# Memory attention computed by token tiles with the norm root inside the exponential, the norm weight row loaded in thirds, and a new order of the work

## The chip, the cores and the metric

The kernel runs on the 8 cores of one Trainium2 chip; each core computes one of the 8 batch elements, and nothing is exchanged between cores. The metric is the device time of the slowest core in microseconds (us), smaller is better.

## The reference, cut to what matters

One layer with D = 1024, 2048 tokens per core and three sub-layers, each of the form x = x + rmsnorm(f(rmsnorm(x))):

```
x = x + rmsnorm(concat(rmsnorm(fox), rmsnorm(chunked)) @ w_out, g_mix_post)     # token mixing, 8 + 8 heads of 64
h = rmsnorm(x, g_mem_pre);  mem_n = rmsnorm(mem, g_mem_kv)                       # 256 memory tokens, 4 heads of 256
p = softmax((h @ w_mq)_head . (mem_n @ w_mk)_head / 16)                          # over the 256 memory tokens
x = x + rmsnorm((p @ (mem_n @ w_mv)_head) @ w_mo, g_mem_post)
h = rmsnorm(x, g_ff_pre)
x = x + rmsnorm(relu(h @ w_ff1)**2 @ w_ff2, g_ff_post)                           # w_ff1 1024 x 4096
```

rmsnorm(x, g) = x * rsqrt(mean(x*x) + 1e-6) * g. The forget gate adds a running sum over the tokens of log sigmoid(h @ w_gate + b) to the logits of the first 8 heads.

## The kernel before, in words

The tokens are cut into 4 blocks I = 0 to 3 of 512, and a block into 4 tiles t of 128. For each block the kernel does the input projections (`pj`), attention (`sa` scores, exponential and masks, `sb` the product with V, `nm` the division), the output projection (`op`, site "mix"), the memory attention, its output projection (`op`, site "mem"), then `f1` (32 units, each a 128-wide stripe of the hidden layer for 512 tokens) and `f2` (32 units) and `fo` (the last norm and the residual).

**Sites.** I call a site the border of two sub-layers. At the site "mem" the sum of squares of x (ScalarE, `xa`, L907), its root (ScalarE, Ln L909 and Exp L911), the scaling of x by the root to bf16 (VectorE, `xb`, L1116), eight transposes into one PSUM bank (TensorE, `tr`, L686) and the copy out of PSUM (VectorE, L1128, L1130) follow each other for each token tile; the site "ff" is the same with the gain in the copy. Ahead of a site `op` gives for each tile two halves of 512 columns: the sum of squares of each half (ScalarE, L985), the product with the norm's weight row `gbc` (VectorE, L1264), the sum of the two halves' squares (VectorE, L1266), its root (ScalarE, L997 and L999) and the addition to x in two halves (VectorE, `ob`, L1278).

**Memory attention.** The memory's keys and values are folded into w_mq and w_mo once, in block 0 (`kk`, `vk`, `kw`, `vw`), spilled to DRAM as folded_k and folded_v, and read back for every block. Unit `q` (L835) computes the logits with memory tokens on the partitions and all 512 tokens of the block as columns: 8 units of 8 matmuls, each of which waits for the transposes of all four token tiles. ScalarE takes exp(logit / 16) (L1006). Unit `mn` (L843), one a head, sums over the partitions with a matrix of ones on TensorE (2 matmuls of 512 columns), takes Ln and Exp(-x) of the sum on ScalarE (L1012, L1014) and multiplies on VectorE (L1288, two of 512 columns). `op` of the site "mem" waits for a head's result before the matmuls that use it, so its first token tile needs all four heads of all 512 tokens.

**Gate sums.** `cs` (L734) sums the log gates with 8 fp32 matmuls of 8 columns a block.

**Weights.** POOL's DMA queue loads 1 MB slabs (bf16 in SBUF, from fp32 in DRAM) into 5 buffers, each as soon as the last matmul of the slab before it in that buffer has run. In the last block three more buffers are taken from dead tensors.

**The row `gbc`.** It is 128 partitions by 1024 fp32, holds one norm weight at a time and is loaded by SP's queue: g_mix_post for `op` mix, then g_mem_post, then g_ff_post. In program order of SP the load of g_mix_post for block I+1 stands behind the four stores of block I, each of which waits for its `fo`.

**The order.** Each engine runs its own instructions in the order of one list. `schedule()` (L258) forms that list from streams, one letter for each kind of unit, and the string `ORDER` (L30) says which stream comes next: S is a batch of four `sa`, V a batch of four `sb`, n `nm`, o `op`, b `ob`, X Z T are `xa`, `xb`, `tr` of the sites mem and ff, x z t those of the sites ahead, q d are `q` and `mn`, f F `f1` and `f2`, r `fo`, K, p and Q projections, k l m w the folding. So the attention of block J = I + 1 lies between the units of block I in a mix that the string fixes.

## Time and profile before

| | us |
|---|---|
| median of 3 runs | 1106.59 (1101.54 to 1108.14) |
| span of the profiled execution, slowest core (core 2) | 1100.4 |
| the eight cores' spans | 1091.8 to 1100.4 |
| TensorE busy in it | 1001.7 (91%) |
| TensorE idle | 98.7 |
| ScalarE busy | 593.8 (54%) |
| VectorE busy | 538.0 (49%) |

The profile gives the span of its execution, from the first to the last instruction; what lies around the span is not profiled. The fastest of the three timed runs is 1.1 us above the span and the median 6.2 us. PE is TensorE, PEld its weight loads, DVE VectorE, ACT ScalarE, POOL GpSimd, SP the queue of SyncE.

### The profile page before, as it was taken

Reading aid. Unit: us, or ns where it says so; the run is one execution under the profiler, and the core shown is the slowest. Engines: PE = TensorE matmul, PEld = TensorE weight load, DVE = VectorE, ACT = ScalarE, POOL = GpSimd, SP = SyncE. Lnnn points to the kernel's source line nnn. Section 1 sums busy time; section 2 is a strip of 40 time slices with the busy share of each in tenths; the row PEclk is TensorE's granted clock in tenths of the full one; section 3 lists DMA queues with packets and bytes.
Section 4 is the critical chain, followed back from the end, with each engine's and each line's share of the span. In section 5 each row is a group of like instructions: output and inputs, shape, how many; then the busy total and the mean of one; then the engine's idle time right before and its main releaser. Section 6 shows DMA issues by size and latency. Waiting matters only on the chain.

```text
span 1100.4 us, 23410 instructions; the slowest of 8 cores (1091.8 to 1100.4 us)
## 1 busy us (share of the span) xinstructions
PE 1001.7 (91%) x7682; PEld 599.3 (54%) x7776; DVE 538.0 (49%) x1216; ACT 593.8 (54%) x1442; POOL 94.4 (9%) x133
## 2 busy tenths in 40 slices
PE   4898888897999999898799999889889999999996
PEld 2344554444546776344455587544444577564685
DVE  3356646557764113537775311454666543475213
ACT  3345357687763454567676355666866633544211
POOL 2000010011000011000001001000100101010000
PEclk9999999998999999999899999999989999999998
DMA  9995997797987978783887677856487798989931
GB/s 156 193 179 95 199 157 128 230 157 123 147 123 115 151 115 155 235 177 52 151 138 120 114 138 107 188 192 136 66 187 119 132 197 204 153 119 202 171 66 77
DMA packets 91044, 161.24 MB, mean 147 GB/s; under 512 B 7600, under 2 KB 74416, under 8 KB 84656
## 3 DMA queue, kind: packets, MB, share of 16 engines
q0 software_dynamic: 79504, 121.66, 69.1%
q1 hardware_dynamic: 10992, 37.75, 10.6%
q8 instruction: 67, 1.10, 0.4%
q10 hardware_dynamic: 432, 0.32, 0.1%
q14 instruction: 49, 0.40, 0.1%
HBM read 252.01 MB, written 12.58 MB: 240 GB/s over the span
## 4 chain that ended last, share of the span: by engine, by line
PE 72%; ACT 10%; issue 6%; DVE 5%; DMA 5%; ACTq 0%; POOL 0%; DVEq 0%; SPq 0%; POOLq 0%
PE bank L676 47%; PE bank L870 19%; PE bank L804 4%; ACT pt L965 3%; DMA wsl<-w_in 2%; ACT arena L907 2%; DMA gbc<-g_mix_post 1%; PE bank L686 1%; ACT yn L974 1%; DMA folded_k<-arena 1%; ACT junk L985 1%; DVE xres L1278 1%; DMA arena<-x 1%; ACT arena L965 1%; ACT f32p L1019 1%
## 5 line engine op out<-in xcount | busy, mean ns | idle before, releaser
L676 PE MATMUL bank<-actT,wsl 128*128 128x512 bf16 x1551 | 360.1, 383 | 15.6 <-DMA wsl<-w_in 3.1
L676 PEld LDWEIGHTS bank<-actT,wsl 128*128 128x128 bf16 x1600 | 152.1, 99 | 198.3 <-issue 33.4
L965 ACT ACTIVATE pt<-bank,biasI 128x512 bf16<-128x512 f32 (+3 forms) x288 | 158.9, 635 | 68.5 <-PE bank L676 68.2
L870 PE MATMUL bank<-wsl,arena 128*128 128x256 bf16 x1600 | 182.7, 273 | 0.0
L676 PE MATMUL bank<-wsl,actT 128*128 128x512 bf16 x736 | 174.2, 384 | 8.9 <-DVE arena L1264 2.7
L870 PEld LDWEIGHTS bank<-wsl,arena 128*128 128x128 bf16 x1600 | 153.8, 98 | 31.3 <-issue 11.5
L676 PEld LDWEIGHTS bank<-wsl,actT 128*128 128x128 bf16 x768 | 72.7, 99 | 96.1 <-issue 20.7
L1019 ACT ACTIVATE f32p<-bank 128x512 f32<-128x512 f32 x128 | 76.6, 600 | 89.8 <-PE bank L676 87.2
L1295 DVE TENSOR_TENSOR arena<-f32p 128x512 bf16<-128x512 f32 x128 | 87.9, 691 | 72.7 <-ACT f32p L1019 71.8
L965 ACT ACTIVATE pt<-bank,small 128x128 bf16<-128x128 f32 (+3 forms) x192 | 85.3, 530 | 10.3 <-PE bank L676 8.6
L1361 POOL DMA_DIRECT2D wsl<-w_ff x54 | 39.9, 740 | 419.0 <-PE bank L676 339.1
L1030 ACT ACTIVATE junk<-bank 128x256 bf16<-128x256 f32 x64 | 24.1, 385 | 76.7 <-PE bank L870 76.5
L686 PE MATMUL bank<-cbf,arena 128*128 128x128 bf16 x336 | 28.3, 233 | 40.3 <-DVE arena L1116 32.8
L985 ACT ACTIVATE junk<-bank 128x512 bf16<-128x512 f32 x64 | 38.4, 599 | 35.8 <-PE bank L676 34.9
L1218 DVE TENSOR_TENSOR pt<-pt,cbf 128x128 bf16<-128x128 bf16 x192 | 37.4, 221 | 38.8 <-ACT pt L965 36.2
L676 PE MATMUL bank<-qz,fkT 64*128 64x512 bf16 (+3 forms) x320 | 48.2, 352 | 6.1 <-DVE arena L1264 3.9
L1264 DVE TENSOR_TENSOR arena<-bank,gbc 128x512 f32<-128x512 f32 x48 | 32.4, 687 | 40.5 <-ACT junk L985 25.1
L804 PE MATMUL bank<-fv,pt 128*128 128x65 bf16 x1008 | 45.5, 193 | 6.5 <-ACT pt L965 3.4
L686 PEld LDWEIGHTS bank<-cbf,arena 128*128 128x128 bf16 x336 | 22.8, 104 | 52.1 <-issue 48.8
L804 PEld LDWEIGHTS bank<-fv,pt 128*128 128x128 bf16 x1008 | 41.3, 97 | 18.0 <-issue 9.8
L1312 DVE TENSOR_TENSOR actT<-bank,gbc 128x512 f32<-128x512 f32 x16 | 11.1, 692 | 71.2 <-ACT junk L1030 71.1
L1130 DVE TENSOR_TENSOR actT<-bank,small 128x1024 bf16<-128x1024 bf16 x32 | 38.9, 1217 | 2.8 <-PE bank L686 2.7
(152 smaller groups left out, 1064.2 us busy)
## 6 DMA issues: line engine op xcount, KB each, us to landing
wsl<-w_ff POOLq DMA_DIRECT2D x54, 1024.0 KB, 11.1
wsl<-w_in POOLq DMA_DIRECT2D x16, 1024.0 KB, 11.3
arena<-x SPq DMA_DIRECT2D x16, 512.0 KB, 7.8
wsl<-w_out POOLq DMA_DIRECT2D x8, 1024.0 KB, 11.6
wsl<-folded_k POOLq DMA_DIRECT2D x8, 1024.0 KB, 7.5
wsl<-folded_v POOLq DMA_DIRECT2D x8, 1024.0 KB, 7.4
xres<-x SPq DMA_DIRECT2D x12, 512.0 KB, 9.5
out<-xres SPq DMA_DIRECT2D x12, 512.0 KB, 5.8
```

What stands on the lines that cost most here:

```text
L676: inst = eng.matmul(out, lhsT=l, rhs=r, start=(first and i == 0), stop=(last and i == len(pairs) - 1))
L686: inst = eng.transpose(b[:, c, :], xn[:, c * 128:(c + 1) * 128], ident_bf)
L804: inst = eng.matmul(O[:, t * VW:t * VW + 65], lhsT=pt_of(u)[:, t * 128:(t + 1) * 128], rhs=vt[:, 2 * m + e, 0:65], start=(j == first and t ...
L870: inst = eng.matmul(b[:, c0:c0 + 256], lhsT=arena[:, kg * 16 + i, t * 128:(t + 1) * 128], rhs=wt[:, i, :], start=(opens and i == 0), stop= ...
L965: eng.activation(out=pt_of(u)[:, n0:n1], in_=bank_of(u)[:, n0:n1], func=AF.Exp, bias=bias, scale=1.0).then_inc(s["ac_ex"], 1)
L985: eng.activation(out=junk[:], in_=bank_of(u)[:, :], func=AF.Square, accum_out=post_col(site, t, h)).then_inc(s["ac_ps"], 1)
L1019: eng.activation(out=rl[:], in_=bank_of(u)[:, :], func=AF.Relu).then_inc(s["ac_rl"], 1)
L1130: eng.tensor_tensor(out=dst[:, :, t * 128:(t + 1) * 128], in0=b, in1=gb, op=ALU.mult).then_inc(s["dv_tr"], 1)
L1218: inst = eng.tensor_tensor(out=P[:, c0:c0 + w], in0=P[:, c0:c0 + w], in1=mk, op=ALU.mult)
L1264: eng.tensor_tensor(out=tmp, in0=bank_of(u)[:, :], in1=row[:, h * 512:(h + 1) * 512], op=ALU.mult).then_inc(s["dv_pg"], 1)
L1295: eng.tensor_tensor(out=arena[:, f, :], in0=rl[:], in1=rl[:], op=ALU.mult).then_inc(s["dv_f1"], 1)
L1361: eng.dma_start(out=slab_buf(key), in_=slab_src(key)).then_inc(slab_sem(key)[0], 16)
```

## The change

In words: (1) the site mem no longer scales x: `xb` is a copy to bf16, and the root is the per-partition scale of the exponential. (2) The logits have tokens on the partitions: 8 units `sc(t, h)` of 8 matmuls with 512 columns (2 heads by 256 memory tokens); each waits for its own token tile alone. ScalarE takes two exponentials of 256 columns with a running sum each; `pn` on VectorE takes 4 reciprocals in one instruction and scales 4 stripes of 256 columns in place; `pt` transposes the tile in 8 transposes, and ScalarE copies 1024 columns out of PSUM. `op` mem waits for its own tile alone. (3) The site ff scales x by the root of the site mem, not by its own; since relu(c h)**2 = c**2 relu(h)**2 the norm behind takes c out, and `ff_eps` (3 instructions on VectorE a tile) corrects the 1e-6 in it; Ln and Exp of `xa` ff are gone. (4) The sum of the halves' squares is gone from behind the second half: the first half's goes into the bias of Ln. (5) `gbc` is loaded in three parts (columns 0 to 511, 512 to 767, 768 to 1023) with a semaphore each; for the next block parts 0 and 1 are loaded ahead of the stores, part 2 behind the first store. (6) `cs` uses 2 fp32 matmuls of 32 columns. (7) Waits for the reuse of buffers are written out (`store_free`, in `tr`, `op`, `f1`, `f2`). (8) `ORDER` is another string.

```diff
@@ parts of ORDER: the sites of block 1, between the last f2 of block 0 and the first f1 of block 1
-rKrKVSoooboKVSXZboKTXoZboTXZoVSbKTXKVnSZKQTKqqVSdqqVSqdqVSdqqVSdVSoobVnSooXZbooTXZbVSoTXZVSoQbyTXZyTVSYf
+rnoSrVQVroooSQYbSZXVoboTZbKXoZoTVXbdqqSqTqdVDSqqDSxdZXVQonoVxTobZDSoXbSVToZVSoTSbZVzqSVXdqSQVDtTnVzoSobZVSKTSVyztXxf
@@ front_beats
-    for hm in range(8):
-        beats.append((1.0, [("q", I, hm)] + ([("mn", I, hm // 2 - 1)] if hm in (2, 4, 6) else [])))
-    beats.append((0.6, [("mn", I, 3)]))
+    for t in range(4):
+        beats.append((1.0, [("sc", I, t, 0), ("sc", I, t, 1), ("pn", I, t), ("pt", I, t)]))
@@ pe_program, cs
-            for t in range(4):
-                mm(b[:, 16 * t:16 * t + 8], [(tri_f, fl[:, t, :])])
-                inst = mm(b[:, 16 * t + 8:16 * t + 16], [(ones_f, fl[:, t, :])])
+            sums = b[:, 0:64].rearrange("p (t x) -> p t x", x=16)
+            mm(sums[:, :, 0:8], [(tri_f, fl[:, :, :])])
+            inst = mm(sums[:, :, 8:16], [(ones_f, fl[:, :, :])])
@@ pe_program, op
-                    pe.wait_ge(s["dv_mo"], n["dv_mo", (I, k // 2)])
+                    pe.wait_ge(s["ac_mo"], n["ac_mo", (I, t)])
@@ pe_program, q and mn become sc and ptr
+        def sc(u):
+            _, I, t, h = u
+            pe.wait_ge(s["dv_tr"], n["dv_tr", ("mem", I, t)])
+            mm(b[:, :], [(h2T[I][:, k, t * 128:(t + 1) * 128], wt[:, k, :]) for k in range(8)]).then_inc(s["pe_sc"], 1)
+        def ptr(u):
+            pe.wait_ge(s["dv_pn"], n["dv_pn", (I, t)])
+            for k in range(8):
+                inst = eng.transpose(b[:, k, :], mem_p(I, t)[:, k * 128:(k + 1) * 128], ident_bf)
@@ act_program, xa at mem and ff
+                inst = eng.activation(out=junk[:], in_=src, func=AF.Square, accum_out=c)
+                if site == "ff":
+                    inst.then_inc(s["ac_xr"], 1)
+                    return
@@ act_program, ob, sc, ptr
-            chain(eng.activation(out=post_col(site, t, 3), in_=post_col(site, t, 2), func=AF.Ln, bias=EPS, scale=1.0 / D))
+            chain(eng.activation(out=post_col(site, t, 3), in_=post_col(site, t, 1), func=AF.Ln, bias=post_col(site, t, 2), scale=1.0 / D))
+            for e in range(2):
+                inst = eng.activation(out=mem_p(I, t)[:, c0:c0 + 256], in_=bank_of(u)[:, e * 256:(e + 1) * 256], func=AF.Exp,
+                                      scale=xn_col(("mem", I, t), 2), accum_out=den_col(t, 2 * h + e))
+            eng.copy(out=oT[I][:, :, t * 128:(t + 1) * 128],
+                     in_=bank_of(u)[:].bitcast(BF16).rearrange("p (c q) -> p c q", c=8)).then_inc(s["ac_mo"], 1)
@@ dve_program, xb, pn, ff_eps
+                if site == "mem":
+                    eng.tensor_copy(out=xnp(site, I, t), in_=norm_src(site, I, t)).then_inc(s["dv_xn"], 1)
+                    return
+                dve.wait_ge(s["ac_xr"], n["ac_xr", ("mem", I, t)])
+            chain(eng.reciprocal(out=rdn_col(t, 0, 4), in_=den_col(t, 0, 4)))
+            for hd in range(4):
+                part = mem_p(I, t)[:, hd * 256:(hd + 1) * 256]
+                inst = eng.tensor_scalar(out=part, in0=part, scalar1=rdn_col(t, hd), scalar2=None, op0=ALU.mult)
+            chain(eng.tensor_scalar(out=v, in0=c, scalar1=1.0 / D, scalar2=EPS, op0=ALU.mult, op1=ALU.add))
+            chain(eng.tensor_scalar(out=w, in0=v, scalar1=root, scalar2=root, op0=ALU.mult, op1=ALU.mult))
+            eng.scalar_tensor_tensor(out=fe_col(I, t), in0=w, scalar=EPS, in1=w, op0=ALU.mult, op1=ALU.mult).then_inc(s["dv_fe"], 1)
@@ sp_program
+            row = g_mix_post_d if I + 2 < NSB else g_ff_post_d
+            if I + 1 < NSB:
+                for part in range(2):
+                    sp.wait_ge(s["dv_fg"], n["dv_fg", (I, part + 1, 2)])
+                    load_gbc(row, part)
             for t in range(4):
                 sp.wait_ge(s["dv_fo"], n["dv_fo", (I, t)])
                 eng.dma_start(out=out_d[rows, :], in_=xr(I, t)).then_inc(d[f"st{t}"], 16)
-            if I + 1 < NSB:
-                sp.wait_ge(s["dv_fg"], n["dv_fg", (I, 3, 2)])
-                load_gbc("mix", g_mix_post_d) if I + 2 < NSB else load_gbc("ff", g_ff_post_d)
+                if t == 0 and I + 1 < NSB:
+                    sp.wait_ge(s["dv_fg"], n["dv_fg", (I, 3, 2)])
+                    load_gbc(row, 2)
```

In both strings the letters that lie between the marks can be counted: between the last f2 of block 0 and the first f1 of block 1 the string before has 8 K, 2 Q and 13 S, the new one 2 K, 4 Q and 15 S. For block 2 it is 8 K, 3 Q and 17 S before, and 3 K, 4 Q and 20 S in the new one. In block 0, from the last w to the first o of the site mem, the string before has 5 q, 1 Q, 5 V and 5 S; the new one has 5 q, 1 T, 2 D, 1 V and 2 S. Between the first and the last f of blocks 0, 1 and 2 stand 14, 12 and 15 S before, and 9, 5 and 9 in the new one, which has 10 and 9 K there in blocks 0 and 1, where the string before has none. In the new string D is `pt`, d is `pn` and q is `sc`.

## Rows read from the trace of the kernel before

**Rows 1.** The page: engines' busy time and the granted clock over 40 slices.

```profile
PE 1001.7 (91%) x7682; PEld 599.3 (54%) x7776; DVE 538.0 (49%) x1216; ACT 593.8 (54%) x1442; POOL 94.4 (9%) x133
...
PEclk9999999998999999999899999999989999999998
```

**Rows 2.** Windows, thirds: start:end, length, busy us (instructions), clock, DMA share, GB/s.

```profile
0.00:80.00 80.00, 58.14 (x386) 29.77 (x392) 32.87 (x74) 28.57 (x66) 9.98 (x15) 0.96 1.01 173
80.00:820.00 740.00, 675.92 (x5378) 394.28 (x5445) 379.97 (x889) 454.58 (x1079) 62.76 (x86) 0.98 0.79 145
820.00:1100.40 280.40, 267.62 (x1924) 175.22 (x1942) 125.18 (x254) 110.64 (x298) 21.67 (x32) 0.99 0.78 142
```

**Rows 3.** Window of the sites of block 1, same columns.

```profile
424.00:540.00 116.00, 99.43 (x709) 52.17 (x719) 67.46 (x148) 77.11 (x199) 8.15 (x12) 0.96 0.73 157
```

**Rows 4.** Windows of f2 of block 0 with attention; of block 3's end.

```profile
300.00:420.00 120.00, 119.14 (x1050) 79.72 (x1059) 40.96 (x109) 60.60 (x137) 10.12 (x15) 1.00 0.81 126
...
980.00:1090.00 110.00, 109.74 (x758) 74.43 (x761) 35.85 (x63) 27.87 (x74) 5.04 (x9) 1.00 0.71 128
```

**Rows 5.** Transposes of the sites (L686), 80 to 820 us: waited for, us, times.

```profile
  DVE arena L1116: 17.8, 8
```

**Rows 6.** Timeline of the longest stall, site ff of block 1: start, us, engine.

```profile
525.36 1.41 DVE L1278 SCALAR_TENSOR_TENSOR xres<-arena,stat,xres 128x512 f32<-128x512 f32 x2
...
527.05 1.06 ACT L907 ACTIVATE arena<-xres 128x1024 bf16<-128x1024 f32 x1
...
529.15 0.75 DVE L1116 TENSOR_SCALAR arena<-xres,stat 128x1024 bf16<-128x1024 f32 x1
...
530.15 1.01 PE L686 MATMUL bank<-cbf,arena 128*128 128x128 bf16 x8 [5.45 <-DVE arena L1116]
```

**Rows 7.** Windows around late `gbc` (two) and the stalls at ff (three).

```profile
440.00:456.00 16.00, 12.16 (x66) 5.44 (x69) 7.34 (x17) 8.87 (x22) 0.00 (x0) 1.00 0.82 270
712.00:725.00 13.00, 9.27 (x51) 4.02 (x52) 4.37 (x8) 6.73 (x14) 0.54 (x1) 0.89 0.74 227
250.00:262.00 12.00, 7.65 (x64) 4.43 (x62) 10.37 (x24) 6.84 (x21) 1.43 (x2) 0.72 0.95 147
524.00:535.00 11.00, 5.33 (x49) 3.79 (x48) 9.33 (x17) 6.56 (x22) 0.55 (x1) 0.69 1.05 178
791.00:804.00 13.00, 6.26 (x76) 4.36 (x77) 9.65 (x22) 9.56 (x26) 0.87 (x1) 0.74 0.99 161
```

**Rows 8.** Timelines where `gbc` is late, blocks 1 and 2.

```profile
450.21 1.29 DVE L1264 TENSOR_TENSOR arena<-bank,gbc 128x512 f32<-128x512 f32 x2 [7.48 <-DMA gbc<-g_mix_post]
...
721.03 0.69 DVE L1264 TENSOR_TENSOR arena<-bank,gbc 128x512 f32<-128x512 f32 x1 [7.94 <-DMA gbc<-g_mix_post]
```

**Rows 9.** Groups by line and shape: busy us, mean ns, idle before.

```profile
L676 PE MATMUL bank<-actT,wsl 128*128 128x512 bf16 x1551 | 360.1, 383 | 15.6 <-DMA wsl<-w_in 3.1 <-ACT f32p L1019 2.5 <-ACT fv L941 2.5
...
L1218 DVE TENSOR_TENSOR pt<-pt,E 128x256 bf16<-128x256 bf16 x72 | 20.4, 290 | 8.1 <-ACT pt L965 6.4
...
L965 ACT ACTIVATE pt<-bank,small 128x256 bf16<-128x256 f32 x48 | 20.2, 478 | 2.1 <-PE bank L676 1.8
...
L1288 DVE TENSOR_TENSOR actT<-arena 128x512 bf16<-128x512 bf16 x24 | 15.4, 688 | 35.3 <-ACT arena L1014 35.3
...
L1006 ACT ACTIVATE arena<-bank 128x512 bf16<-128x512 f32 x24 | 14.3, 597 | 17.1 <-PE bank L676 16.8
L1030 ACT ACTIVATION_READ_ACCUMULATOR junk<-bank 128x1 f32 x64 | 13.1, 205 | 0.0
...
L816 PE MATMUL bank<-cbf,yn 128*128 128x128 bf16 x128 | 10.0, 225 | 2.0 <-DVE yn L1244 2.0
...
L676 PE MATMUL bank<-fl,cf 128*128 128x8 f32 x64 | 7.7, 255 | 1.4 <-DVE fl L1179 1.4
```

**Rows 10.** DMA issues of POOL and SP: KB each, median us to landing.

```profile
wsl<-folded_v POOLq DMA_DIRECT2D x8, 1024.0 KB, 7.4
...
folded_v<-arena SPq DMA_DIRECT2D x3, 512.0 KB, 5.0
```

297 lines of the change are left out of this document (197 added, 100 removed).

## The prediction

> **What bounds the kernel now.** I began with the page: TensorE is busy for 91% of the span, the other engines for about half, and the granted clock is 9 tenths or more everywhere [rows 1]. So TensorE is the bound, and there are three things to gain: its idle time, its time at the low clock, its work. Second, the windows. In 0 to 80 us TensorE idles 21.9 us and in 820 to 1100 us 12.8 us; the one is the start-up, which waits for the first loads, the other mostly the last norm and its store, and the change touches neither. Between 80 and 820 us it idles 64.1 us at a mean clock of 0.98 [rows 2]. Third, stages: f2 of block 0 with attention beside it has 0.9 us idle in 120, the end 0.3 in 110 [rows 4], but the two sites of block 1 have 16.6 idle in 116 and a clock of 0.96 [rows 3]. The loss lies at the sites. Fourth, who ends the idle time there: eight times between 80 and 820 us a transpose waits for the scaled x of L1116, 17.8 us in all [rows 5]. The timeline of the longest (5.45 us) shows the chain: `ob` ends at 526.8, only then the sum of squares starts (527.05), its root follows, the scaling starts at 529.15 and the transposes at 530.15 [rows 6]. Fifth, the clock: around the three stalls at the site ff the windows show 0.72, 0.69 and 0.74 over 12, 11 and 13 us [rows 7], a stretch at 1.2 instead of 2.4 GHz after each; the missing share is 3.4 us in each (0.28 x 12, 0.31 x 11, 0.26 x 13). Sixth, VectorE waits 7.5 and 7.9 us for `gbc` in blocks 1 and 2 [rows 8], with all evacuations and masks queued behind it; TensorE idles 3.8 of 16 and 3.7 of 13 us around it, the second at clock 0.89 [rows 7].
>
> **The root leaves the chain (sites mem and ff).** From the end of `ob` to the start of the scaling the root costs 529.15 - 526.8 = 2.35 us [rows 6]. In the changed kernel neither site waits for it: mem copies x, ff uses the older root. Then the 5.45 us stall is 3.1, and the other seven, 12.35 us together and 1.8 each, are gone where they were under 2.35. The gain lies between 8 x 2.35, cut to the 17.8 us that there are, and nothing (if what is next in line, VectorE's own queue, holds the transposes as long). I take 13. With stalls that short I expect two of the three low-clock stretches to go, 7 us of 10.2. **Term: -20 us**, ends 0 and -28.
>
> **Memory attention by token tiles.** The eight logit units no longer wait for four tiles, nor `op` mem for four heads; no wait of that kind is large before, so I count it only as what pays for lost cover below. Work of TensorE: `mn` goes, 32 matmuls at 0.232 us (360.1/1551) = -7.4 us; `pt` comes, 128 transposes at 0.078 (10.0/128) = +10.0 [rows 9]. Logit matmuls are as many as before. ScalarE, for one block: before 8 exponentials at 0.60 and 8 passes of Ln and Exp at about 0.6; after, 16 exponentials with a sum. The trace has none with both; the nearest are 0.478 for 256 columns with a bias read by partition and 0.205 for reading the sum, so 0.68 each, 10.9 us [rows 9]. The copy of 1024 bf16 columns from PSUM is not in the trace on ScalarE; bounds are 0.60 (512 columns [rows 9]) and 1.06 (1024 of fp32 from SBUF [rows 6]), I take 1.0. Without Ln and Exp of ff (about 0.4 a tile by the 0.2 of a small read [rows 9]) that is 10.9 + 4.0 - 9.6 - 1.6 = +3.7 us a block. VectorE drops 8 x 0.69; the four in-place scalings of 256 columns are new and lie below the 0.29 of a 256-column product; with the reciprocal, a tile is at most 1.4, a block 5.5 against 5.5 [rows 9], plus some 2 us of `ff_eps`. Both engines are half idle over the span, so the work costs nothing by itself; if it isn't covered, see the slow rival.
>
> The Trainium skill, in "TensorE: Matmul & The Clock Gate", Part 4 (PE-mode transpose), gives about 275 ns for a 128x128 bf16 transpose inside a kernel and says that transposes don't raise the clock as matmuls do. By that the 128 new ones would be 35 us, 25 more than my term, if they ran one after the other. In the trace each lasts 225 ns, but 128 of them occupy 10.0 us [rows 9]: they overlap, and the sum goes by this.
>
> **Gate sums.** 64 recorded fp32 matmuls take 7.7 us, 0.12 each [rows 9]; 16 are left. With 32 columns for 8 they cost between 0.12 and four times that, so the change is between -5.8 and 0; they hang on their loads more than on 8 columns, so -5.8. **Term for TensorE's work: -7.4 + 10.0 - 5.8 = -3 us**, ends +3 and -6.
>
> **`gbc` in parts.** Part 0, which the first half of the first tile needs, is loaded while f2 still runs; part 2 no longer stands behind four stores. The waits of 7.5 and 7.9 us should go almost wholly. What TensorE can get of it is the idle time and clock in the two windows, 3.8 + 3.7 + 0.11 x 13 = 9 us [rows 7, 8]; the evacuations behind then have to be done all the same. **Term: -7 us**, ends -9 and 0.
>
> **The root behind `op`** (sum of halves into the bias): one VectorE instruction and one hop of some 0.15 us leave the chain of each tile; that is inside the rounding, 0. **Waits written out:** they name work that the new order puts far ahead (the last scores of a head before its query buffer is overwritten, the last f2 before a temporary); what queues behind them on VectorE and ScalarE would be evacuations. I take 0, with +3 if some bite.
>
> **The order.** Two things in it can be counted. Against the cover: the sites of blocks 1 and 2 each have four projections fewer (K and Q together), 4 x 8 x 0.232 = 7.4 us of TensorE work a block, and two or three attention batches more. The projections stand in f1 now, where TensorE was full anyway. So up to 15 us of cover is gone; the tile-wise pipeline gives most of it back, as q, D and o of different tiles fill each other's waits. **Term: +4 us**, ends 0 and +15. In block 0, the last folded piece must be stored (5.0 us) and read back (7.4) [rows 10] before the first `op` mem: 12.4 us. Between them stand 5 q, 1 T and 2 D and little attention, some 12.5 us of TensorE work, where the order before had 17 or more. This is at its limit; I take 0, ends -3 and +5.
>
> **Sum:** -20 - 3 - 7 + 4 = -26 us against the profiled 1100.4 us, a span of about 1074. The median of the three runs lies 6.2 us above that span and I carry this over: 1106.6 - 26 = **1080.6 us**. Its own range is 1070 to 1092.
>
> **Rivals.**
> *More is gained (1058).* All 17.8 us of stalls, 10.2 of clock, 9 of `gbc`, 3 of work and 8 to 9 of the 38 us that remain idle between 80 and 820 us (small gaps of about 1 us). For it: the stages with even cover show that 99% busy can be had [rows 4]. Against it: the sites are chains, with no better cover.
> *Only the plain parts pay (1100).* The transposes wait for VectorE's queue instead of ScalarE; `gbc` and work give -10, lost cover takes 4 back: 1106.6 - 6. For it: before the transposes VectorE was busy 9.3 of 11 us in the window of the long stall [rows 7].
> *ScalarE becomes the bound at the sites (1122, slower).* Before, it is busy 77.1 of 116 us there, TensorE 99.4 [rows 3]. Added are 3.7 us of its own and two more attention batches, 2 x 4 x 0.6 = 4.8, so 8.5 us a block, and its queue is in order: an exponential or copy that waits holds the attention behind it. If that replaces the stalls one for one (no -20) and the 8.5 us lie on the path in three blocks, the time is 1106.6 + 25 - 10 = 1122. It decides once ScalarE's busy time there exceeds TensorE's; by my sum it has 86 against 95, so it would take a bad interleaving.
> *Transposes cost in full (1106).* The skill's price above would give 1080.6 + 25; in this kernel's terms, transposes that don't overlap. The 10.0 us for 128 of them speaks against it.
>
> **How the numbers follow.** Forecast 0.52, more gained 0.18, plain parts 0.16, ScalarE bound 0.11, full transposes 0.03. A measurement of this kernel can tell about 1% from no change, so "faster" is below 1095.5 us: the forecast, the larger gain, and about a third of the third case, 0.75; "same" 0.13; "slower" 0.12. The range, 1061 to 1104, leaves out half of the larger gain and the slow end.
>
> **What would show it.** After the change: L1116's wait ahead of the transposes between 80 and 820 us under 6 us; no window at a clock below 0.8 at two of the three sites ff; VectorE's wait for `gbc` under 2 us; TensorE's idle time in that stretch near 45 us instead of 64; its busy time near 995. I'm wrong if the transposes still wait 15 us or more for VectorE, if ScalarE is busier than TensorE at the sites, or if a new DMA wait of several us stands ahead of the first `op` mem of block 0.

## The result, and the profile of the kernel after

The changed kernel takes 1100.88 us, the one before, timed beside it on the same chip, 1103.92 (20 executions each). The ratio is 0.9971, 95% interval 0.9958 to 0.9984: 0.3% faster, 3.0 us, and inside what I called the same. I had forecast 1080.6 us and a gain of 26. Each execution also reports the spans of the eight cores, and that turned out to matter: their mean fell from 1096.8 us (58 executions of the kernel before, timed beside the experiments below) to 1089.8 us (7.0 less), but the slowest core of each execution, which is the metric, only from about 1103 to 1098.8. The cores came to lie 18.3 us apart instead of 12. In some executions of every kernel one die runs slower, at a lower granted clock; ratios, means and spreads here leave those out, medians keep them. In the profiled execution:

```profile
core 2: 1078.7 us, clock 0.987
core 3: 1097.2 us, clock 0.982
```

The page of the kernel after is that of core 3, the slowest. Against [rows 1] TensorE's busy time rose and its clock is even:

```profile
PE 1013.0 (92%) x7824; PEld 588.3 (54%) x7824; DVE 543.1 (50%) x1311; ACT 603.4 (55%) x1492; POOL 95.6 (9%) x133
...
PEclk9999989999999999999999999999999999999999
```

The counts of PE and PEld are equal here. In [rows 1] they are 7682 and 7776: the core that the page of before shows lacks 94 matmuls, and every matmul that is missing looks like idle time. I read past that. Over the six cores of before whose records are complete TensorE idles about 74 us, not the 88.8 that I had for this core without its end.

The windows that answer to [rows 2] and [rows 3], same columns:

```profile
0.00:80.00 80.00, 55.63 (x351) 27.38 (x352) 31.66 (x67) 29.07 (x70) 10.58 (x15) 0.96 1.05 181
80.00:820.00 740.00, 691.46 (x5494) 387.32 (x5492) 383.05 (x946) 456.38 (x1100) 64.50 (x87) 0.98 0.79 145
820.00:1100.00 280.00, 265.89 (x1983) 173.59 (x1981) 128.41 (x299) 117.93 (x323) 20.56 (x31) 0.99 0.78 142
...
424.00:540.00 116.00, 105.67 (x845) 56.83 (x843) 66.01 (x158) 83.58 (x215) 9.93 (x14) 0.99 0.61 146
```

From 80 to 820 us TensorE idles 48.5 us instead of 64.1, at the sites of block 1 10.3 instead of 16.6, and there the clock is 0.99. That looks like a gain of 15 us, but busy time grew, the first 80 us hold 2.5 us less work, and part of the 64.1 was missing records: over the cores with complete records the idle time from 80 to 820 us is 54.2 us before and 46.2 after, 8 us less.

The waits that I had aimed at did go. One line's waits, transposes of the sites from 80 to 820 us, answering to [rows 5], and then what VectorE's product with `gbc` (L1366, before L1264) waited for, answering to [rows 8]:

```profile
  ACT f32p L1051: 2.2, 1
  DVE arena L1206: 2.1, 2
```

```profile
  DMA gbc<-g_mix_post: 0.5, 1
```

17.8 us became 2.1 and 15.4 became 0.5. In their place stand others. The chain of waits of TensorE over the whole span (us, times, longest); the 11.8 of the first row is the start of the kernel:

```profile
PE bank L699 <- DVE arena L1206: 15.6, 5, 11.8
PE bank L689 <- DVE actT L1228: 9.8, 5, 4.2
PE bank L689 <- DMA wsl<-w_out: 6.8, 2, 4.4
PE bank L689 <- DVE arena L1366: 6.0, 13, 0.9
PE bank L689 <- DMA wsl<-w_in: 5.1, 3, 1.9
```

L1228 is the copy of the transposed x out of PSUM. The timeline at the start of f1 of block 1 shows what holds it; it answers to [rows 6]:

```profile
525.91 1.00 SPq L1504 DMA_DIRECT2D arena<-x  x2
...
529.91 8.79 PE L689 MATMUL bank<-actT,wsl 128*128 128x512 bf16 x40 [0.36 <-DVE actT L1228]
...
539.00 1.06 ACT L933 ACTIVATE arena<-arena 128x1024 bf16<-128x1024 f32 x1 [5.01 <-DMA arena<-x]
...
540.85 0.75 DVE L1206 TENSOR_SCALAR arena<-arena,stat 128x1024 bf16<-128x1024 f32 x1 [6.91 <-ACT stat L937]
...
542.88 3.55 PE L689 MATMUL bank<-actT,wsl 128*128 128x512 bf16 x8 [4.17 <-DVE actT L1228]
```

The reader is to see the order of events: five units of f1 run from 529.9 (40 matmuls), SP has issued the load of x at 525.9, ScalarE's square waits 5.01 us for it and starts at 539.0, 13 us after the issue, and with it wait VectorE's scaling (6.91), the copy L1228 behind the scaling in VectorE's queue, and the sixth unit of f1 (4.17), which needs the PSUM bank that this copy empties. The chain has the form of the one that the change took the root out of, but it belongs to the first norm (site mix) of block 3, two blocks ahead, whose units the new order puts among the first units of f1, and what holds it is a transfer. The DMA issues, answering to [rows 10] (KB each, median us to landing):

```profile
wsl<-w_ff POOLq DMA_DIRECT2D x56, 1024.0 KB, 12.3
wsl<-w_in POOLq DMA_DIRECT2D x16, 1024.0 KB, 18.8
arena<-x SPq DMA_DIRECT2D x16, 512.0 KB, 10.4
```

Before, the same three took 11.1, 11.3 and 7.8 us. I worked out the stages from the order string, by which every recorded matmul belongs to a unit, for the six cores of each execution whose records are complete (us, means over those cores; in brackets TensorE's idle time and what the low clock costs there; a site runs from the start of the last f2 to the first f1):

```
                                before              after               after, half slabs (e8)
90 us to first f1 of block 0    171.1 (24.1 + 5.4)  171.1 (22.8 + 7.4)  149.6 (10.2 + 0.3)
f1 and f2 of block 0            170.5 ( 2.5 + 0.0)  173.6 ( 2.8 + 0.0)  173.8 ( 2.5 + 0.6)
sites of block 1                 99.0 (14.1 + 3.5)   87.5 ( 7.7 + 0.3)   86.5 ( 6.9 + 0.0)
f1 and f2 of block 1            165.7 ( 0.3 + 0.5)  178.1 ( 8.3 + 2.8)  174.4 ( 5.2 + 1.7)
sites of block 2                104.0 (13.1 + 5.4)   92.0 ( 4.3 + 1.7)   91.2 ( 3.8 + 1.1)
f1 and f2 of block 2            172.3 ( 1.1 + 0.0)  178.7 ( 1.4 + 0.0)  178.7 ( 1.4 + 0.0)
whole span: idle + low clock    74.0 + 17.6         69.3 + 14.2         50.7 + 4.6
```

At the sites of blocks 1 and 2 the forecast came true: they are 11.5 and 12.0 us shorter, and idle time and low clock there cost 22 us less (36.1 to 14.0). Part of the rest is attention moved into f1 and f2: those of block 2 are 6.4 us longer with as little idle time. But in f1 and f2 of block 1, which had been full, 10.3 us of idle time and low clock are new (the wait of the timeline above is the largest piece), and block 0 up to its first f1, where some of the stalls lay too, takes 171.1 us in both.

Three of the prices that I had bounded stand in the groups by line and shape (busy us, mean ns), with the transposes and the gate sums:

```profile
L1038 ACT ACTIVATE arena<-bank,stat 128x256 bf16<-128x256 f32 x48 | 22.5, 485 | 3.5 <-PE bank L689 3.3
...
L1045 ACT COPY actT<-bank 128x1024 bf16<-128x1024 bf16 x16 | 16.3, 1019 | 3.6 <-PE bank L861 3.6
...
L1392 DVE TENSOR_SCALAR arena<-arena,stat 128x256 bf16<-128x256 bf16 x48 | 10.6, 282 | 1.4
...
L1038 ACT ACTIVATION_READ_ACCUMULATOR arena<-bank,stat 128x1 f32 x48 | 10.4, 217 | 0.0
...
L861 PE MATMUL bank<-cbf,arena 128*128 128x128 bf16 x96 | 7.3, 219 | 1.3 <-DVE arena L1392 1.0 <-ACT arena L1038 0.3
...
L861 PE MATMUL bank<-cbf,fv 128*128 128x128 bf16 x32 | 2.4, 219 | 0.0
...
L689 PE MATMUL bank<-fl,cf 128*128 128x32 f32 x16 | 2.3, 270 | 1.4 <-DVE fl L1278 1.4
```

An exponential with its sum is 0.485 + 0.217 = 0.70 us (0.68 taken), the copy 1.02 (1.0), a scaling 0.28 (below 0.29), the 128 transposes 7.3 + 2.4 = 9.7 us (10.0), and the gate sums fell by 7.7 - 2.3 = 5.4 us (5.8). The prices were right. What they are worth was not.

### The profile page after: what moved, and what is told of

Its sections match the earlier page's. It is cut to its first block, busy times and chain, and to the rows that moved or that the text cites. A ratio compares the mean times of both kernels' runs of the same rounds, so it can differ in the third digit from the quotient of the medians.

```text
span 1097.2 us, 23844 instructions; the slowest of 8 cores (1078.7 to 1097.2 us)
## 1 busy us (share of the span) xinstructions
PE 1013.0 (92%) x7824; PEld 588.3 (54%) x7824; DVE 543.1 (50%) x1311; ACT 603.4 (55%) x1492; POOL 95.6 (9%) x133
## 3 DMA queue, kind: packets, MB, share of 16 engines
q0 software_dynamic: 79504, 121.66, 68.5%
## 4 chain that ended last, share of the span: by engine, by line
PE 63%; DMA 20%; ACT 8%; issue 4%; DVE 4%; SPq 1%; POOL 1%; ACTq 0%; DVEq 0%; POOLq 0%
PE bank L689 39%; PE bank L885 18%; DMA wsl<-w_in 6%; DMA arena<-x 5%; PE bank L816 4%; ACT pt L992 3%; DMA wsl<-w_mqT 2%; DMA wcq<-w_cq 2%; PE bank L699 1%; DMA xres<-x 1%; DMA xres<-mem 1%; DMA folded_k<-arena 1%; DMA out<-xres 1%; DMA wsl<-folded_v 1%; ACT arena L933 1%
## 5 line engine op out<-in xcount | busy, mean ns | idle before, releaser
L689 PE MATMUL bank<-actT,wsl 128*128 128x512 bf16 x1312 | 301.2, 383 | 14.6 <-DVE actT L1228 9.8
L689 PE MATMUL bank<-wsl,actT 128*128 128x512 bf16 x960 | 228.1, 387 | 16.9 <-DMA wsl<-w_out 6.8
L689 PEld LDWEIGHTS bank<-actT,wsl 128*128 128x128 bf16 x1312 | 124.6, 99 | 164.9 <-issue 29.7
L885 PE MATMUL bank<-wsl,arena 128*128 128x256 bf16 x1792 | 207.3, 273 | 0.5 <-DVE qz L1260 0.5
L885 PEld LDWEIGHTS bank<-wsl,arena 128*128 128x128 bf16 x1792 | 171.5, 98 | 30.4 <-issue 7.6
L689 PEld LDWEIGHTS bank<-wsl,actT 128*128 128x128 bf16 x960 | 90.7, 99 | 124.0 <-issue 32.9
L1051 ACT ACTIVATE f32p<-bank 128x512 f32<-128x512 f32 x128 | 76.2, 599 | 108.6 <-PE bank L689 95.7
L689 PE MATMUL bank<-qz,fkT 64*128 64x512 bf16 (+3 forms) x320 | 51.6, 351 | 6.9 <-DVE arena L1366 3.3
L1366 DVE TENSOR_TENSOR arena<-bank,gbc 128x512 f32<-128x512 f32 x48 | 32.9, 688 | 45.0 <-ACT junk L1012 44.4
L1317 DVE TENSOR_TENSOR pt<-pt,E 128x256 bf16<-128x256 bf16 (+1 forms) x120 | 30.8, 264 | 39.6 <-ACT pt L992 38.1
L816 PEld LDWEIGHTS bank<-fv,pt 128*128 128x128 bf16 x1008 | 38.9, 97 | 20.5 <-issue 15.6
L816 PE MATMUL bank<-fv,pt 128*128 128x65 bf16 x1008 | 46.2, 193 | 3.0 <-ACT pt L992 1.9
L1228 DVE TENSOR_TENSOR actT<-bank,small 128x1024 bf16<-128x1024 bf16 x32 | 38.5, 1216 | 6.0 <-PE bank L699 5.9
L1380 DVE SCALAR_TENSOR_TENSOR xres<-arena,stat,xres 128x512 f32<-128x512 f32 x48 | 33.9, 747 | 9.3 <-ACT stat L1027 6.9
## 6 DMA issues: line engine op xcount, KB each, us to landing
wsl<-w_ff POOLq DMA_DIRECT2D x56, 1024.0 KB, 12.3
wsl<-w_in POOLq DMA_DIRECT2D x16, 1024.0 KB, 18.8
arena<-x SPq DMA_DIRECT2D x16, 512.0 KB, 10.4
wsl<-w_out POOLq DMA_DIRECT2D x8, 1024.0 KB, 11.5
```

The lines of the kernel that those rows point to most:

```text
L689: inst = eng.matmul(out, lhsT=l, rhs=r, start=(first and i == 0), stop=(last and i == len(pairs) - 1))
L816: inst = eng.matmul(O[:, t * VW:t * VW + 65], lhsT=pt_of(u)[:, t * 128:(t + 1) * 128], rhs=vt[:, 2 * m + e, 0:65], start=(j == first and t ...
L885: inst = eng.matmul(b[:, c0:c0 + 256], lhsT=arena[:, kg * 16 + i, t * 128:(t + 1) * 128], rhs=wt[:, i, :], start=(opens and i == 0), stop= ...
L1051: eng.activation(out=rl[:], in_=bank_of(u)[:, :], func=AF.Relu).then_inc(s["ac_rl"], 1)
L1228: eng.tensor_tensor(out=dst[:, :, t * 128:(t + 1) * 128], in0=b, in1=gb, op=ALU.mult).then_inc(s["dv_tr"], 1)
L1317: inst = eng.tensor_tensor(out=P[:, c0:c0 + w], in0=P[:, c0:c0 + w], in1=mk, op=ALU.mult)
```

## The experiments

Sixteen kernels ran. "Mean" is the mean of the eight cores' spans over all executions of a kernel that its ratio uses; it doesn't depend on which core is the slowest, and I compare small effects by it. Its standard error is 0.1 to 0.4 us for the kernels before and after, e1, e3, e4, e6, e9, e11 and e15, 0.5 to 0.8 for e2, e5, e13, e14 and e16, and about 1 for e7, e8, e10 and e12. The ratio is to the kernel before, timed beside it; the four groups of its executions have means of 1096.6 to 1096.9 us.

```
kernel                  median   ratio   95%             mean     spread
before                  1103.92  1                       1096.8   12
after                   1100.88  0.9971  0.9958-0.9984   1089.8   18.3
e1_order_before         1101.16  0.9963  0.9950-0.9977   1094.6   10.8
e2_own_root             1102.68  0.9976  0.9964-0.9989   1096.3
e5_row_whole            1102.44  0.9992  0.9976-1.0008   1096.3
e4_fold_order           1100.13  0.9959  0.9944-0.9974   1091.2   14.2
e3_late_x               1098.02  0.9945  0.9925-0.9966   1087.7   18.7
e6_gate_apart           1103.62  0.9989  0.9969-1.0009   1091.4
e7_transposes_twice     1103.96  1.0011  0.9970-1.0052   1093.1
e8_half_slabs           1071.56  0.9694  0.9665-0.9724   1061.3   12.6
e9_before_half_slabs    1100.81  0.9978  0.9963-0.9994   1094.6
e10_contiguous          1143.49  1.0367  1.0342-1.0393   1131.6   26.9
e11_before_contiguous   1116.97  1.0113  1.0098-1.0129   1109.2   12.1
e12_both                1129.27  1.0229  1.0201-1.0258   1119.3
e13_mended              1096.03  0.9922  0.9893-0.9952   1086.8   15.8
e14_k_first             1096.71  0.9922  0.9894-0.9950   1086.3
e16_half_early          1085.45  0.9822  0.9801-0.9843   1075.9
e15_mended_half         1062.56  0.9613  0.9593-0.9634   1057.3   6.9
```

### The parts without the order, and single parts undone

**e1_order_before**: all the parts, with `ORDER` of before; only the new unit D (`pt`) is put in.

```diff
@@ ORDER, the sites of block 1
-SFrVSFrnoSrVQVroooSQYbSZXVoboTZbKXoZoTVXbdqqSqTqdVDSqqDSxdZXVQonoVxTobZDSoXbSVToZVSoTSbZVzqSVXdqSQVDtTnVzoSobZVSKTSVy
+SFrKrKVSoooboKVSXZboKTXoZboTXZoVSbKTXKVnSZKQTKqqVSdqDqVSqdqDVSdqDqVSdVSDoobVnSooXZbooTXZbVSoTXZVSoQbyTXZyTVSY
```

> The changed kernel with the order string of the kernel before; only the 16 letters of the new unit pt are put in, each after the next logit unit. All other parts of the change stay. Theory A (the parts are worth some 10 us and the new order gives most of it back through loads that come late in block 0 and an x unit that waits for its DMA ahead of f1 in block 1): 1085 to 1095 us, faster than the changed kernel at 1101; no wait for w_out, w_mo or w_mqT above 1 us. Theory B (the parts need the new order, and without it they cost as much as they give): 1100 to 1110 us, with the transposes of the sites waiting 15 us or more. Theory C (the work of TensorE sets the time and both orders cover it equally): 1101 within 3.

1101.16 us, mean 1094.6: the parts alone give 2.2 us of mean span. The wait of the transposes from 80 to 820 us is smaller, but it is there:

```profile
PE bank L699 <- DVE arena L1206: 11.6, 4, 4.6
```

**e2_own_root**: e1, and the site ff scales by its own root again; the three instructions of `ff_eps` are gone with it.

```diff
 if site == "ff":
-    dve.wait_ge(s["ac_xr"], n["ac_xr", ("mem", I, t)])
-    root = xn_col(("mem", I, t), 2)
+    dve.wait_ge(s["ac_xr"], n["ac_xr", u[1:]])
+    root = xn_col(u[1:], 2)
```

> As e1_order_before, and the site ff takes its own root again: Ln and Exp of x ahead of the scaling on ScalarE, no ff_eps. If the root's place in the chain is worth what the prediction gave it (2.35 us at each of the exposed transposes of ff), this is 5 to 8 us slower than e1_order_before. If VectorE's queue holds the transposes as long anyway, it is within 2 us of it.

The mean is 1.7 us longer than e1's, about two and a half times the standard error of the difference. The same wait:

```profile
PE bank L699 <- DVE arena L1199: 13.8, 6, 5.1
```

On all eight cores these sums agree within 0.6 us. So 17.8 us [rows 5] became 13.8 by the tile-wise memory attention and the free site mem, 11.6 with the older root at the site ff too, and 2.1 only with the new order. The root is out of the chain, and the longest of these waits still lasts 4.6 us of 5.45: the transposes then wait for what stands ahead of the scaling on VectorE and for `ob`. That is the "plain parts" rival, in the order of before.

**e5_row_whole**: e1, and `gbc` in one load behind the four stores.

```diff
-c0, c1 = GBC_PARTS[part]
-eng.dma_start(out=gbc[:, c0:c1], in_=bcast_row(dram, c0, c1)).then_inc(d[f"gbc{part}"], 16)
+if part == 2:
+    eng.dma_start(out=gbc[:], in_=bcast_row(dram, 0, D)).then_inc(d["gbc0"], 16)
```

> As e1_order_before (changed kernel, order of before), with the norm row loaded as one again, behind the four stores of the block. If the split is worth what the prediction gave it, 5 to 9 us slower than e1_order_before. If TensorE's backlog hid most of the wait of VectorE, 0 to 3 us slower in the mean of the spans.

The wait is back, and the mean is 1.7 us longer than e1's:

```profile
DVE arena L1366 <- DMA gbc<-g_mix_post: 13.9, 2, 7.0
```

13.9 us of VectorE's time cost 1.7 us of span. It was undone in the order of before, since the new one puts the last norm's stores of a block behind the first `op` of the next, which needs the row; with the new order it wasn't tried.

**e6_gate_apart**: the kernel after, with the gate sums of before.

```diff
-inst = mm(sums[:, :, 8:16], [(ones_f, fl[:, :, :])])
+for t in range(4):
+    mm(b[:, 16 * t:16 * t + 8], [(tri_f, fl[:, t, :])])
+    inst = mm(b[:, 16 * t + 8:16 * t + 16], [(ones_f, fl[:, t, :])])
```

> The changed kernel with the gate sums as 8 matmuls of 8 columns again. By the work in the traces (7.7 us before, 2.0 after) 4 to 6 us more in the mean span if TensorE's work counts in full; 0 to 2 if waits for loads absorb it.

**e7_transposes_twice**: the kernel after, with the 8 transposes of each `pt` written out twice.

```diff
-for k in range(8):
-    inst = eng.transpose(b[:, k, :], ...)
+for _ in range(2):
+    for k in range(8):
+        inst = eng.transpose(b[:, k, :], ...)
```

> The changed kernel with the 8 transposes of each pt unit issued twice (128 more). By the occupancy in the trace (0.06 to 0.08 us each) the mean span grows by 7 to 10 us; by 0.22 to 0.28 us each it would grow by 28 to 35; if the sites have slack on TensorE there, by less than 4.

Undoing the gate sums costs 1.6 us of mean span, for 5.9 us of TensorE's busy time (8.2 us for the 64 matmuls, 2.3 for the 16). 128 more transposes cost 3.3 us of mean span; the two groups of L861 above became 12.7 and 4.2 us, so 7.2 us of busy time, 0.056 each. The intervals of both ratios overlap after's, so these two sizes rest on the means alone, with standard errors of 0.6 and 1.1 us. The Trainium skill, in "TensorE: Matmul & The Clock Gate", Part 4 (PE-mode transpose), gives about 275 ns for one such transpose in a kernel; added up for 128 that is an estimate of 35 us. The trace doesn't agree with that sum: each record lasts 219 ns, and eight in a row overlap, so that 128 more occupy 7.2 us.

### The order

**e3_late_x**: the kernel after, with the x units of the next block but one behind the first 8 units of f1 (blocks 0 and 1).

```diff
-...VTnzyxxtVyfffffftfffffffSff...
+...VTnytVyffffffffxzffxfftfSff...
```

> The changed kernel with the units x, z (and t) of the next but one block moved behind the first 8 units of f1 in blocks 0 and 1; nothing else. Theory A: the stall of 4 to 6 us that TensorE has some 5 units into f1 of block 1, and the low clock after it, go: mean of the cores' spans 5 to 7 us lower, about 1095 us. Rival (the stall comes from VectorE's evacuation of the transposes): the stall stays at 3 us or more and the time is within 2 us of 1101.

Median 1098.02, mean 2.1 us less than after's; the intervals of the two ratios overlap. The wait of the timeline above was gone: in f1 and f2 of block 1 TensorE's waits for L1228 fell from 5.3 to 0.4 us (means of six cores). But the stage took 177.4 us instead of 178.1, with 7.8 us idle instead of 8.3, since the waits for w_in there rose from 1.1 to 3.9 us and waits for w_ff (1.7) were new. The stall had moved to the next load.

**e4_fold_order**: the order of before up to the folding of block 0, the new one behind it.

```diff
-ORDER = "zxzzzxtttxxtpgcxpppzptxz..." (start and folding of after)
+ORDER = "xzxztxztxzttpgcppppxpzxz..." (start and folding of before, up to the 16th o)
```

> The changed kernel with the order of the kernel before up to the last op of block 0 (folding included), and the new order from there, with x, z, t spread over f1 of block 0 and two attention batches dropped from there since they come earlier. Theory A (late slabs in block 0): no wait for w_out, w_mo, w_mqT above 1 us, the spans of the cores 10 us apart at most instead of 18, the slowest core 8 to 12 us faster, about 1090. Rival (the loads are late because the DMA queues are full there, whatever the order): waits for slabs stay at 8 us or more and the time is 1098 to 1103.

1100.13 us and a mean of 1091.2, 1.4 more than after. With the order of before in block 0, TensorE waits for no slab between 90 us and the first f1 (0.0 us instead of 11.5), but the stage still takes 171.3 us against 171.1: waits for evacuations on VectorE and ScalarE stand in their place, as in the kernel before. The new order removes these waits and gets waits for slabs for them.

### The supply of slabs

In e1, e3 and e4 nothing moved the median by more than 3 us from that of the kernel after, whichever stall was gone. What the new waits had in common was the transfers.

**e8_half_slabs** and **e9_before_half_slabs**: the kernel after and the kernel before, in which every slab but the first in each buffer brings only 4 of its 8 row groups, so that POOL's queue moves 66.6 MB instead of 121.7. The other half of the weights' rows is left out; all other instructions stand.

```diff
-eng.dma_start(out=slab_buf(key), in_=slab_src(key)).then_inc(slab_sem(key)[0], 16)
+ks = slice(0, 8 if slab_at[key][1] == 1 else 4)
+eng.dma_start(out=slab_buf(key)[:, ks, :], in_=slab_src(key)[:, ks, :]).then_inc(slab_sem(key)[0], 16)
```

> The changed kernel with half of the rows of every weight slab loaded (the other half of a buffer keeps what the slab before it left, so the matmuls are the same in number and length); the first slab of a buffer is whole. Theory D (the gain was given back to the supply of slabs, which the new order asks for in denser runs, and two neighbouring cores compete for it): the mean of the cores' spans falls by 8 us or more, to 1080 or below, the spans lie within 8 us of each other instead of 18, and the slowest core is at 1085 or below. Rival (order of the engines, not supply): the mean falls by less than 4 us and the spread stays above 14.

> The same halving in the kernel before. Theory D: it gains little, 1 to 4 us of mean span (1097 to 1094), since no wait for a slab stands in its trace beyond 1 us of idle a core; so with halved slabs the change is worth 14 us or more. Rival: both kernels gain the same.

This was the decisive pair. The kernel before gains 2.2 us of mean span from half the traffic, the changed one 28.5 (1089.8 to 1061.3). With the supply relieved the change is worth 1094.6 - 1061.3 = 33.3 us of mean span and 31.6 of the slowest core's. By the table of stages 21.5 us of what e8 gains on the kernel after lie ahead of the first f1 of block 0, 3.7 in f1 and f2 of block 1, and at most 1 in any other stage. Block 0's first 100 us behind the start, after and e8:

```profile
80.00:180.00 100.00, 87.64 (x666) 49.24 (x664) 58.45 (x147) 51.91 (x123) 9.80 (x11) 0.95 0.86 140
```

```profile
80.00:180.00 100.00, 93.61 (x712) 52.75 (x712) 67.39 (x165) 60.30 (x145) 9.75 (x13) 0.98 0.68 123
```

The wait for w_out is gone to 1.6 us, and a slab of w_ff lands in 6.5 us:

```profile
PE bank L689 <- DMA wsl<-w_out: 1.6, 1, 1.6
```

```profile
wsl<-w_ff POOLq DMA_DIRECT2D x56, 512.0 KB, 6.5
arena<-x SPq DMA_DIRECT2D x16, 512.0 KB, 10.5
```

The waits that name a DMA in the kernel after from 80 to 820 us add up to 14.1 us only (w_out 6.8, w_cq 3.0, w_in 1.8, folded_v 1.0, w_mo 0.8, w_mqT 0.7). The last row of the table closes the sum in another way: idle time falls by 18.6 us and what the low clock costs by 9.6, together 28.2, of which 1.2 go into more work; the spans of these cores differ by 27.0 us. So beside the waits themselves the stretches at the lower clock count that lie behind them.

**e16_half_early**: half slabs only ahead of the first f1 of block 0 (the folding, and w_mq, w_mo, w_out of block 0); it leaves out half of those weights' rows.

```diff
+early = key[0] in ("k", "v", "mqT", "mo1") or key == ("in", 1, "fq") or (key[0] in ("out", "q", "mo") and key[1] == 0)
+ks = slice(0, 4 if early and slab_at[key][1] > 1 else 8)
```

> The changed kernel with half of each slab loaded only for the weights used before f1 of block 0 (folding, the output projection and memory attention of block 0). If block 0 is where the supply costs, this gives 15 us or more of the 28 that e8_half_slabs gave in the mean span, and the spans of the cores draw together; if it costs all over, 3 to 8.

Mean 1075.9, 13.9 us less than after, about half of e8's gain. That doesn't say that the other half is lost behind block 0: up to the first f1 of block 0 the stage is 16.0 us shorter (155.1), and 1.1 and 1.8 us are lost again in f1 and f2 of blocks 0 and 1, less than 1 at each of the sites, where the slabs are whole; e8, which also halves w_in and w_ff, gains 5.5 us more ahead of that f1.

**e10_contiguous** and **e11_before_contiguous**: the kernels after and before with the weights relaid in DRAM, so that each partition's part of a slab is one run. The bytes are the same; the profile counts 22160 packets in POOL's queue instead of 79504.

```diff
-return wview(w_ff1_d)[:, :, key[2] * 512:(key[2] + 1) * 512]
+return slab_view(w_ff1_d, key[2])
```

> The changed kernel with every 1 MB weight slab laid out as one piece a partition on the host, as w_ff2 already is; the bytes are the same, but the 64 slabs that came in packets of 1 KB (117 ns a KB in the trace of the changed kernel) come in packets of 8 KB (78 ns a KB). Theory D (supply of slabs): the DMA share falls from 0.8 to 0.67 or so and the time to 1075 to 1088 us. Rival (bytes and not packets limit, or HBM): no change, 1098 to 1103.

> The same layout in the kernel before. Theory D: little to gain, 1099 to 1104 us, as with halved slabs; so with this layout the change is worth 15 us or more. Rival: both gain the same.

I had inferred that the price of the small packets made the slabs late. The inference was wrong: 43 us slower than the kernel after, and 13 us slower for the kernel before. The page and the waits of e10 show why (DMA queue: packets, MB, share; then issues; then waits):

```profile
q0 software_dynamic: 22160, 121.66, 58.7%
...
wsl<-w_in POOLq DMA_DIRECT2D x16, 1024.0 KB, 10.2
arena<-x SPq DMA_DIRECT2D x16, 512.0 KB, 15.3
```

```profile
ACT arena L930 <- DMA arena<-x: 84.3, 10, 23.4
```

```profile
PE bank L686 <- DVE actT L1225: 31.6, 7, 22.6
```

POOL's queue takes less of the DMA engines' time (68.5% to 58.7%) and w_in lands in 10.2 us instead of 18.8, but the loads of x on SP's queue take 15.3 us instead of 10.4, and ScalarE waits 84.3 us for them instead of 28.1. In the chain that ended last there are two of over 31 us:

```profile
115.79 34.82 DMA arena<-x
...
551.00 31.20 DMA arena<-x
```

In e11 the same loads take 10.0 us and ScalarE's waits for them are 24.3 us. In the kernel before itself the loads take 7.8 us, and ScalarE hardly waits for them:

```profile
ACT arena L907 <- DMA arena<-x: 3.6, 2, 3.1
```

So the order of before is hit in the same way, only less: 21 us more of such waits, against 56 in the new order. The Trainium skill, in "DMA: Bandwidth & Descriptors", "Queues, rings and completion order", says that each DMA engine goes round-robin between its queues and drains a whole packet, a group of descriptors, from one before it turns to the next. If longer pieces make those turns longer for POOL's queue, SP's loads get less of the engine; the rows of e10 agree (15.3 against 10.4). That is an argument and not shown: whether what the profile counts as a packet is such a turn, no run here tells, and none changed the size of SP's pieces.

**e12_both**: e10 with the start of the order of before and the late x of e3.

```diff
-ORDER = ("zxzzzxtttxxtpgcx...
+ORDER = ("xzxztxztxzttpgcx...
```

> e10_contiguous with two mends of the order: the first 12 letters as before, and x, z, t behind the first 8 units of f1 in blocks 0 and 1 (as in e3_late_x). With the supply of slabs relieved, the 5 us of the late x unit are no longer given back as waits for w_in and w_ff: 5 to 8 us below e10_contiguous. Rival: the stall moves on as in e3_late_x, and it is within 3 us.

1129.27: 14 us better than e10, and ScalarE's waits for x only fell from 84.3 to 76.3 us. The layout isn't mended by moving these units. Why it costs the kernel before 13 us stays open.

### A version that beats both

**e13_mended**: the kernel after with the start of before, e3's late x, the x units of block 0's folding a few letters later, and one load of x in block 1 ahead of the row g_ff_post in SP's queue.

```diff
-"...VyxxitpPPSQll..." "...VSzmlpVmlnSYkmmmlylzmm..."
+"...VyitpPPSQll..."   "...VSxzmlpVmlnSYkmmmlylxzmm..."
+if site == "mem" and I == 1:
+    load_xs(I + 2, 2)
```

> The changed kernel, whole slabs in the layout of before, with an order mended where units wait for a load of x: the first 12 letters as before, the two x of block 0 next to the z that need them, x, z, t behind 8 units of f1 in blocks 0 and 1, and SP issues the third x load of block 3 ahead of the g_ff_post row. Theory D': the x units were half of the loss, the slabs the other half; mean span 1083 to 1086 (changed kernel 1089.8), median 1092 to 1096. Rival (as in e3_late_x, each us won turns into a wait for a slab): mean 1087 to 1089.

**e14_k_first**: e13 with all projections k ahead of l, so that each slab is needed for longer.

```diff
-"...itpPPSQllnpSVkSkknVkSpkVYVnSkkVSxzmlpVmlnSYkmmmlylxzmm..."
+"...itpPPSQkknpSVkSkknVkSpkVYVnSklVSxzmlpVmlnSYlmmmlylxzmm..."
```

> As e13_mended, with all eight kk ahead of the eight vk, so that fewer slabs of the folding are held at a time. Counted in the order, the lead of w_out's first slab (from the release of its buffer to its first use, in TensorE's work) grows from 14 to 20 us. Theory D: waits for w_out fall by 3 us or more a core and the mean span with them. Rival: within 1 us of e13_mended.

**e15_mended_half**: e13 with the half slabs of e8, half of each weight's rows left out.

> As e13_mended with half of each slab loaded (as in e8_half_slabs). It bounds what the supply of slabs still costs there: theory D says 20 us or more below e13_mended, 1065 to 1070; if the mends had freed the kernel from the supply, less than 8.

e13 takes 1096.03 us, ratio 0.9922 (0.9893 to 0.9952), 0.8% less than before, and the same computation. e14 doesn't differ from it, and that was a miss: it was to give w_out's first slab 20 us of TensorE's work between the release of its buffer and its first use instead of 14, and the waits for w_out between 90 us and the first f1 stayed at 6.1 us against 6.2 (means of six cores), while those for w_mqT rose from 2.2 to 3.6. On its slowest core:

```profile
PE bank L689 <- DMA wsl<-w_out: 5.5, 2, 4.7
```

So this distance, counted for one slab by itself, doesn't set its wait. e13 still waits for slabs where e15 doesn't (the first two of e13, the third of e15):

```profile
PE bank L689 <- DMA wsl<-w_in: 7.8, 2, 5.4
PE bank L689 <- DMA wsl<-w_out: 6.7, 2, 4.7
```

```profile
PE bank L689 <- DMA wsl<-w_in: 3.8, 2, 2.9
```

e15, at 1062.56, shows what is left for a kernel that could be fed: f1 and f2 of block 1 take 169.6 us there, with 2.1 idle, so the late x and the slabs together hold that stage.

## Why the prediction was wrong

**What bounds the kernel now.** The reading of the views was right in its order and wrong in one row: 64.1 us of idle time held missing matmuls, which the two counts in [rows 1] show. The whole span has some 15 us less idle time than I had on this core. The start of the sum was high as well: I took the median of three runs, 1106.6, and twenty runs give 1103.9, so that 2.7 us of the forecast's 1080.6 are not of the mechanism.

**The order** is the step that failed. I counted its cover in TensorE's work and took +4. Of DMA I counted one store and one readback in block 0. I did not count that an order in which TensorE waits less asks for slabs and for x sooner, with the same 122 MB. By my count of the two orders, the order of before left at least 17 us of TensorE's work between the release of a slab's buffer and its first use; the new one leaves 14.3 for the first slab of w_out in block 0. In the profiled execution (core 3) the two slabs of w_out in block 0 needed 13.9 and 20.8 us from issue to landing, 12.3 and 14.5 before, and the medians of w_mqT and w_mo rose from 15.0 and 15.8 to 22.2 and 25.6. That the margin shrinks could have been counted ahead; how much is lost by it could not, as e14 shows. The missing term is 28.5 us (e8), of which the kernel before loses 2.2 too (e9), so 26 us that only the change loses: as large as my whole sum. The DMA share of 0.79 stood in [rows 2], and I never asked what it left over. By place: at the sites of blocks 1 and 2 the gain came, 22 us of idle time and low clock; 10.3 us went again in f1 and f2 of block 1, and some 20 us that the new order would have gained in block 0 didn't come.

**The root leaves the chain**, -20. The stalls did go (17.8 to 2.1), and the stretches at the low clock too (no window of 12 us around the three sites ff is below 0.86), but the root is not what did it: at the site ff, the one that was undone alone, it is worth 2.2 us of stall and 1.7 us of span (e1, e2), in the order of before. What stood next in line, which I had named as the lower end, was VectorE's queue and `ob`: 11.6 us. The new order removed 9.5 of it.

**TensorE's work**, -3. The prices held: +9.7 for +10.0, -5.4 for -5.8. At full clock the complete cores show 991.3 us of work in e1 against 997.3 before, so -6. The new order added 7 (998.3 after), and that is why the page says 1013.0 busy, where I had expected 995. Of TensorE's work only a part reaches the span: 1.6 of 5.9 us in e6, 3.3 of 7.2 in e7, by means that are good to about 1 and 2 us.

**`gbc` in parts**, -7. The wait went as forecast (under 2 us; 0.5), and is worth 1.7 (e5). Behind a wait of 7 us TensorE had other work queued, and made up for the rest.

**The root behind `op`, the waits written out**, 0 and 0. The one new wait that I put down to them is 2.2 us, a transpose behind ScalarE's f32p (L1051); they weren't tried alone.

**The rivals.** ScalarE didn't become the bound: it is busy 83.6 of 116 us at the sites of block 1 and TensorE 105.7. The transposes don't cost in full. "Plain parts" lies at 1100, which is the measured time, and e1 carries it, but not for its reason: the stalls of the transposes are nearly gone in the kernel after, and its time comes from the supply. None of my rivals had that in it, though I gave a new DMA wait of several us as a thing that would prove me wrong; it stands ahead of w_out's first use in block 0, not at `op` mem.

**The sum.** With the loads taken out of the way the change is worth 32 to 33 us (e8 against e9), near my -26, but not by my terms: the root and `gbc` are worth 2 us each where they were undone (e2, e5), so that the two numbers are alike is in part luck. Whether the parts or the order bring it wasn't tried apart. Of the 7.0 us of mean span that are left with full loads, 3 to 4 are lost again because the cores lie further apart and the slowest counts.

**What stays open.** Why the new order adds 7 us of TensorE's work: it has 692 changes between kinds of matmul where e1 has 664, and that alone doesn't show a price. Why slabs that have as much or more work ahead of them are still late (e14): POOL's queue brings them one behind the other and also waits for the stores of the folded weights, and neither was tried apart. How the loss in f1 of block 1 divides between x and slabs. Whether the root is worth more in the new order than in the old.

## What to carry to other kernels

Before you price an order that keeps the bound engine busier, work out for each buffer how much work lies between its release and its next use, before and after, and set that against the landing time in the DMA issues. That is a warning and not a price: e14 widened the margin of one slab and gained nothing. Halving the bytes of the loads in both kernels tells in one pair of runs whether supply is the limit. A stall is worth only what remains when the next in its line has been looked up, and a wait on a helper engine costs the bound engine a fraction of its length: here 14 us for 1.7. Where the slowest of several cores is the metric, look at the mean of the cores as well, and compare the counts of matmuls and weight loads on the page before you believe its idle time.

## What the hardware showed that I had not expected

Neighbouring cores seem to compete. In the kernel after the spans of the two cores of a pair (0 and 1, 2 and 3, 4 and 5, 6 and 7) differ by 11.1 us on average and vary against each other from execution to execution (correlation -0.58 to -0.83 once the mean of the execution is taken out, -0.50 to -0.69 without that), other pairs of cores hardly at all (-0.05 and 0.02 on average). Before, the difference was 6.9 us and the correlation -0.4 to -0.6; with half slabs and the mended order (e15) it was 4.2 us. It doesn't go with the traffic as such: half slabs took it from 11.1 to 6.3 us in the kernel after (e8), but left it at 6.5 in the kernel before (e9, 6.4 beside it), and e1, with all the bytes, has 4.9. What the two cores share, no run shows.

Fewer and longer packets on one queue moved the same bytes with less of the DMA engines' time (68.5% to 58.7%) and yet made the kernel 43 us slower; the transfers of the other queue came 5 us later, and ScalarE waited 56 us longer for them.
